# A hybrid decoder step on one core: a ring of two weight chunks in place of three, ten page slots in place of nine

## The chip, the cores and the metric

The kernel runs on one core of a Trainium2 chip. The metric is the device time of one launch in microseconds (us). Five engines are named as in the profile: PE (TensorE) does the matmuls, with PEld for its weight loads; ACT (ScalarE), DVE (VectorE) and POOL (GpSimd) work on tiles; SP (SyncE) issues the transfers, each of which is carried out by the DMA engines.

## What is computed

Two token groups, 512 prompt tokens and 8 x 4 sample tokens (544 columns in all), go through two layers. Cut to what matters here, a layer is:

```
xn = rms_norm(x)
pa, za, b_qkv, zb, c_qkv, zc, m = split(xn @ w_in)            # w_in: 1024 rows
ya = rwkv7_mix(pa) * silu(za)
yb = stick_breaking(b_qkv, paged keys and values) * silu(zb)  # sample: 1024 past positions, 64 pages
yc = dilated_windows(c_qkv) * silu(zc)
merged = sum_i sigmoid(m_i) * (y_i @ w_br_i)                  # i over a, b, c
x = x + merged @ w_out
```

## The kernel before

**Chunks and the ring.** All weights of the projections come through one buffer, `ring`, in chunks of up to 256 columns by 1024 rows (1 MB). The chunks of a layer stand in one list, `CHUNKS`, in the order of use: `proj_a` (7), `proj_b` (6), `proj_c` (27 of 128 columns), `gate` (6), `merge` (24), `out` (4). Chunk n lies in place n % RING. SP loads chunk n as soon as the products of chunk n - RING are complete:

```
if n >= RING:
    sp.wait_ge(products_done, UNITS_AFTER[n - RING])
sp.dma_start(ring[:, n % RING, 0:kts, 0:w], W[source][:, :, c0:c0 + w])
```

SP takes its instructions strictly in the order written; `prefetch` issues the loads of a stage, shifted by RING, so that the first RING chunks of a stage are loaded while the stage before ends.

**Split products.** Most chunks are multiplied in three terms (hi x hi, lo x hi, hi x lo). For that ACT copies the chunk from the ring into `w_hi` (`weights_hi`, line 380) and DVE writes the rest into `w_lo` (`weights_lo`, line 390). Both have two buffers, so the split of a chunk waits, too, for the products of the split chunk two before it. A chunk of 256 columns is two units of 48 matmuls (line 410); a unit fills one of two pairs of PSUM banks, and PE may not begin a unit before the unit two before it was taken out of PSUM.

**The merge.** Twelve pairs of chunks follow each other: an even one from `w_in` (the gate m_i, split products) and an odd one from `w_br_a`, `w_br_b` or `w_br_c` (plain products read from the ring, line 330). A pair is four units. ACT takes the two gate units with a sigmoid (line 2456); DVE multiplies the two branch units by it (line 2500). Behind the sigmoids of pair n, ACT's program has the split of pair n + 2:

```
for n in range(12):
    u = u0 + 11 + 4 * n
    take(u, ACT.Sigmoid)
    take(u + 1, ACT.Sigmoid)
    split.weights_hi(a, 6 + n + 2)
```

In the `gate` stage before it ACT splits a chunk after every second unit, and after the last unit (`j == 10`) the chunk of pair 1. SP's program in the merge is a load per chunk and, in every third turn, a copy of 1.5 MB of the window cache from DRAM to DRAM (`keep_cache`, line 437).

**Out.** Behind the merge ACT splits the second `w_out` chunk, then writes `x_hi`; DVE `w_lo` of that chunk, then `x_lo`. The products of `w_out` go by five token tiles to a chunk; DVE adds each to `x_res` (line 2519), which frees its PSUM unit, and after the five tiles of chunk q it splits chunk q + 2 (q = 0, 1).

**Pages.** The sample group's keys and values are 32 chunks of four pages (1 MB), loaded by `load_pages` (line 1363, four transfers to a chunk, each page number read from a table). Chunk m lies in slot m % NSLOT. Slots 0 to 3 are loaded at the start of the stage, the next ones (`pages_more`) while the prompt's attention runs, and the last three lie in `qkv`, which is free only after that. From then on SP loads one chunk after the other; chunk m waits until chunk m - NSLOT was used.

Of the kernel before, what the change touches and what calls it, by code (L numbers as in the profile page):

```python
# [22 lines left out]
P = 128  # L23
# [4 lines left out]
A_WIDTH, B_WIDTH, C_WIDTH = 512, 512, 384  # L28
# [11 lines left out]
N_PAGES = PAST_LEN // PAGE  # L40
# [19 lines left out]

CW = 256
RING = 3
FIRST_PARTS = 4

# [136 lines left out]
def build(nc, I, O):  # L203
    ctx = ExitStack()
    with ctx:
        uid = [0]

        def sb(name, shape, dt=F32, c=ctx):
            uid[0] += 1
            return c.enter_context(nc.sbuf_tensor(f"{name}_{uid[0]}", shape, dt))  # L210
# [3 lines left out]
        def sem(name):  # L214

            scope, sems = scopes[-1]
            s = scope.enter_context(nc.semaphore(name))
            sems.append(s)
            return s
# [16 lines left out]
        x_split = [sb(n, [P, KT, NT], F32R) for n in ("x_hi", "x_lo")]  # L236
        ring = sb("ring", [P, RING, KT, CW])
        ya = sb("ya", [P, 4, NT])
# [6 lines left out]
        const_in = ctx.enter_context(nc.semaphore("const_in"))  # L245
        weights_in = [sem(f"weights_in{i}") for i in range(RING)]
        products_done = sem("products_done")
# [32 lines left out]
        def load_chunks(sp, first, last):  # L280
            for n in range(first, min(last, len(CHUNKS))):
                source, c0, w, kts = CHUNKS[n]
                if n >= RING:
                    sp.wait_ge(products_done, UNITS_AFTER[n - RING])
                sp.dma_start(ring[:, n % RING, 0:kts, 0:w], W[source][:, :, c0:c0 + w]).then_inc(weights_in[n % RING], 16)  # L285

        def prefetch(sp, stage):
            a, b = PLAN[stage]
            load_chunks(sp, a + RING, b + RING)

# [1032 lines left out]
def stage_stick_breaking(nc, c, e):  # L1323
# [7 lines left out]
    qkv = e.sb("b_qkv", [P, 8 * NT + 5 * B_WIDTH], c=c)  # L1331
# [1 line left out]
    vt = qkv[:, 8 * NT:].rearrange("p (i n) -> p i n", n=B_WIDTH)  # L1333

    NCH, NSLOT = 2 * N_PAGES, 9
    pt_in = e.sem("b_table_in")
    page_in = [e.sem(f"b_page_in{j}") for j in range(NSLOT)]
    new_clear = e.sem("b_new_clear")
# [2 lines left out]
    def slot(m):  # L1342

        i = m % NSLOT
        if i < 4:
            return early_pages[:, i]
        if i < 6:
            return more_pages[:, i - 4]
        n = 4 * B_WIDTH
        return qkv[:, n * (i - 6):n * (i - 5)].rearrange("p (b n) -> p b n", n=B_WIDTH)  # L1350

    def slot_full(eng, m):
        eng.wait_ge(page_in[m % NSLOT], 64 * (m // NSLOT + 1))
# [1 line left out]
    def load_pages(sp, m):  # L1355

        cache, ch = ("cache_b_k", m) if m < NCH else ("cache_b_v", m - NCH)
        half = 4 * N_PAGES * (ch // N_PAGES)
        _, found = nc.values_load_multi_w_load_instructions(
            pages[0:1, half:half + 4 * N_PAGES].rearrange("o (b n) -> o n b", n=N_PAGES)[:, ch % N_PAGES],  # L1360
            engines=[mybir.EngineType.SP], min_val=0, max_val=e.I[cache].shape[1] - 1)
        for j, page in enumerate(found):
            sp.dma_start(slot(m)[:, j, :], e.L[cache][bass.ds(page, 1)].rearrange("a p h d -> p (a h d)")).then_inc(page_in[m % NSLOT], 16)

    def store_tokens(sp, tok, prompt, sample):
        e.store(sp, prompt[e.l, 0].rearrange("(i p) h d -> p i (h d)", p=P), tok[:, 0:TT, :])
        e.store(sp, sample[e.l].rearrange("b t h d -> (b t) (h d)"), tok[0:NDEC, TT, :])
# [15 lines left out]
    with nc.Block() as block:  # L1383
        @block.sync
        def _(sp):
            sp.dma_start(pages[0:1, :], e.I["page_table"].rearrange("b n -> (b n)").unsqueeze(0)).then_inc(pt_in, 16)
            sp.wait_ge(pt_in, 16)
            for m in range(4):
                load_pages(sp, m)
            e.prefetch(sp, "proj_b")  # L1390
            sp.wait_ge(v_ready, 1)
            store_tokens(sp, vt, e.O["b_v_prompt"], e.O["b_v_sample"])
# [108 lines left out]
    c2.close()  # L1501

    more_pages = e.sb("pages_more", [P, 2, 4, B_WIDTH], c=c)

    NQ = 1280
    col = [0, 512, 1024, 896]
# [11 lines left out]
    with nc.Block() as block:  # L1519
        @block.sync  # L1520
        def _(sp):
            for m in range(4, 6):
                load_pages(sp, m)
            sp.wait_ge(k_done, 5)
            store_tokens(sp, kt, e.O["b_k_prompt"], e.O["b_k_sample"])
            e.stores_done(sp)
# [150 lines left out]
    with nc.Block() as block:  # L1677
        @block.sync
        def _(sp):
            for m in range(6, 2 * NCH):  # L1680
                used = m - NSLOT
                if used >= NCH:
                    sp.wait_ge(y_mm, used - NCH + 1)
                elif used >= 0:
                    sp.wait_ge(k_mm, 4 * (used + 1))
                load_pages(sp, m)

        @block.tensor
        def _(pe):
# [11 lines left out]
            def turn_keys(ch):  # L1701
                slot_full(pe, ch)
                for j in range(4):
                    turn(4 * ch + j, [(slot(ch)[:, j, p * P:(p + 1) * P], P) for p in range(4)])
# [18 lines left out]
            for half in range(2):  # L1723
                pe.wait_ge(w_done, half + 1)
                i0 = NKR + 3 * half
                w = zb[half]
                for r in range(2):
                    turn(i0 + r, [(w[:, (4 * r + j) * P:(4 * r + j + 1) * P], P) for j in range(4)])
                turn(i0 + 2, [(w[:, PAST_LEN:NK], NDEC)])
                wait_rounds(i0 + 3)  # L1730
                for page in range(N_PAGES):
                    ch = N_PAGES * half + page
                    slot_full(pe, NCH + ch)
                    for b4 in range(4):
                        R = slice(32 * b4, 32 * b4 + 32)
                        last = pe.matmul(ps[R, 2 * half, :], wT[:, page, R], slot(NCH + ch)[:, b4, :], start=(page == 0), stop=False)
                    if page == N_PAGES - 1:
                        for b4 in range(4):
                            R = slice(32 * b4, 32 * b4 + 32)
                            last = pe.matmul(ps[R, 2 * half, :], wT[0:NDEC, 8, R], vn[:, :], start=False, stop=True)  # L1740
                    last.then_inc(y_mm, 1)
                pe.wait_ge(own_done, half + 1)
                for p in range(4):
                    last = pe.matmul(ps[:, 4 + half, 64 + 16 * p:80 + 16 * p], own[:, p * P:(p + 1) * P], K["rowtoken"][:, :], start=True, stop=True)
                last.then_inc(f_mm, 1)
# [777 lines left out]

STAGES = [stage_norm, stage_rwkv, stage_stick_breaking, stage_windows, stage_output]

# [32 lines left out]
```

## Time and profile before

| | |
|---|---|
| median of 3 runs | 3079.94 us (3079.77 to 3087.85) |
| the profiled execution | 3064.04 us, of it 3062.6 us from the first to the last instruction |
| PE busy | 2605.6 us (85%) |
| DVE / ACT busy | 1220.8 us (40%) / 891.4 us (29%) |
| mean granted TensorE clock | 0.902 |
| `ring` loads of `w_in` | 58 of 1 MB, 5.4 us to landing; 58 of 0.5 MB, 3.9 us |

The busy shares are means over stages with different limits. The profiled execution is 16 us shorter than the median of the runs. The two layers run the same program; in the profile the first merge lies from 1242.6 to 1471.7 us, the second from 2764.9 to 2994.7 us.

### The profile page before, as it was taken

Reading aid. Unit: us, or ns where it says so; the run is one execution under the profiler, and the core shown is the slowest. Engines: PE = TensorE matmul, PEld = TensorE weight load, DVE = VectorE, ACT = ScalarE, POOL = GpSimd, SP = SyncE. Lnnn points to the kernel's source line nnn. Section 1 sums busy time; section 2 is a strip of 40 time slices with the busy share of each in tenths; the row PEclk is TensorE's granted clock in tenths of the full one; section 3 lists DMA queues with packets and bytes.
Section 4 is the critical chain, followed back from the end, with each engine's and each line's share of the span. In section 5 each row is a group of like instructions: output and inputs, shape, how many; then the busy total and the mean of one; then the engine's idle time right before and its main releaser. Section 6 shows DMA issues by size and latency. Waiting matters only on the chain. (4 is left out here: it accounts for less than half of the span.)

```text
span 3062.6 us, 57291 instructions
## 1 busy us (share of the span) xinstructions
PE 2605.6 (85%) x23978; PEld 2262.7 (74%) x23978; DVE 1220.8 (40%) x1856; ACT 891.4 (29%) x1348; POOL 187.1 (6%) x276
## 2 busy tenths in 40 slices
PE   4978988776997779999959889887769978799998
PEld 3878977452997557999958789774539965489998
DVE  4454432231665532222345544322316665322223
ACT  1432023532333522111123321235313435222111
POOL 0012010100111000000000220101001100000000
PEclk9989688897999989999979986898969989899999
DMA  4202432046233083454332034320552230934552
GB/s 135 65 17 71 157 91 92 0 148 210 73 88 105 10 245 117 162 193 174 111 112 69 3 93 138 96 84 1 177 189 77 84 107 1 272 103 163 205 189 85
DMA packets 256947, 345.49 MB, mean 113 GB/s; under 512 B 31800, under 2 KB 215322, under 8 KB 255100
## 3 DMA queue, kind: packets, MB, share of 16 engines
q1 hardware_dynamic: 256684, 341.76, 35.1%
q8 instruction: 192, 3.15, 0.4%
q14 instruction: 71, 0.58, 0.1%
HBM read 322.65 MB, written 102.68 MB: 139 GB/s over the span
## 5 line engine op out<-in xcount | busy, mean ns | idle before, releaser
L410 PE MATMUL ps<-x_hi,w_hi 128*128 128x272 f32 x2656 | 790.7, 298 | 43.1 <-DVE w_lo L390 40.0
L410 PE MATMUL ps<-x_hi,w_lo 128*128 128x272 f32 x2656 | 777.5, 293 | 0.0
L410 PE MATMUL ps<-x_lo,w_hi 128*128 128x272 f32 x2656 | 776.1, 292 | 0.0
L410 PEld LDWEIGHTS ps<-x_hi,w_hi 128*128 128x128 f32 x2656 | 512.0, 193 | 55.0 <-issue 35.9
L410 PEld LDWEIGHTS ps<-x_lo,w_hi 128*128 128x128 f32 x2656 | 512.1, 193 | 1.7
L410 PEld LDWEIGHTS ps<-x_hi,w_lo 128*128 128x128 f32 x2656 | 510.9, 192 | 0.0
L390 DVE TENSOR_TENSOR w_lo<-ring,w_hi 128x2048 fp32r<-128x2048 f32 (+3 forms) x148 | 224.8, 1532 | 389.1 <-ACT w_hi L380 370.7
L380 ACT CAST w_hi<-ring 128x2048 fp32r<-128x2048 f32 (+3 forms) x148 | 188.0, 1290 | 404.7 <-DMA ring<-in_w_in_dram 288.2
L427 PE MATMUL ps<-w_hi,x_hi 128*128 128x256 f32 (+1 forms) x480 | 136.3, 284 | 9.8 <-DVE x_lo L2513 9.8
L427 PE MATMUL ps<-w_hi,x_lo 128*128 128x256 f32 (+1 forms) x480 | 136.6, 285 | 0.0
L427 PE MATMUL ps<-w_lo,x_hi 128*128 128x256 f32 (+1 forms) x480 | 135.6, 283 | 0.0
L2029 DVE RECIPROCAL c_squared<-c_squared 128x544 f32<-128x544 f32 x36 | 127.6, 3545 | 3.0 <-ACT c_squared L1990 3.0
L946 POOL TENSOR_TENSOR inv_lm<-inv_lt,levels 128x256 f32<-128x256 f32 (+1 forms) x82 | 59.8, 758 | 1037.3 <-DVE inv_lt L1001 968.5
L427 PEld LDWEIGHTS ps<-w_hi,x_hi 128*128 128x128 f32 (+1 forms) x480 | 84.0, 175 | 11.5 <-DVE w_lo L390 10.6
L1545 PE MATMUL ps<-b_qkv,k_alone 128*128 128x512 f32 (+3 forms) x128 | 56.5, 606 | 40.6 <-ACT sb L1589 39.2
L2456 ACT ACTIVATE gate<-ps 128x544 f32<-128x544 f32 x70 | 42.8, 622 | 162.4 <-PE ps L410 162.3
L2042 POOL TENSOR_TENSOR c_raw<-c_raw,rot_cos 128x544 f32<-128x544 f32 x36 | 49.4, 1372 | 637.5 <-PE ps L1938 637.5
L427 PEld LDWEIGHTS ps<-w_lo,x_hi 128*128 128x128 f32 (+1 forms) x480 | 84.6, 176 | 0.6
L427 PEld LDWEIGHTS ps<-w_hi,x_lo 128*128 128x128 f32 (+1 forms) x480 | 84.0, 175 | 0.5
L2299 PE MATMUL ps<-ident,c_rows 128*128 128x128 f32 x336 | 60.0, 320 | 26.8 <-DMA c_rows<-in_cache_c_kv_dram 18.7
L1977 ACT ACTIVATE c_raw<-ps,c_norm_w 128x544 f32<-128x544 f32 x36 | 25.8, 716 | 188.8 <-PE ps L1950 94.5
L1545 PEld LDWEIGHTS ps<-b_qkv,k_alone 128*128 128x128 f32 x128 | 31.7, 260 | 65.1 <-issue 30.0
(353 smaller groups left out, 4215.1 us busy)
## 6 DMA issues: line engine op xcount, KB each, us to landing
ring<-in_w_in_dram SPq DMA_DIRECT2D x58, 1024.0 KB, 5.4
c_rows<-in_cache_c_kv_dram SPq DMA_DIRECT2D x40, 768.0 KB, 14.7
ring<-in_w_in_dram SPq DMA_DIRECT2D x58, 512.0 KB, 3.9
out_c_kv_sample_dram<-in_cache_c_kv_dram SPq DMA_DIRECT2D x16, 1524.0 KB, 18.9
pages_early<-in_cache_b_k_dram SPq DMA_DIRECT2D x64, 256.0 KB, 3.3
pages_early<-in_cache_b_v_dram SPq DMA_DIRECT2D x64, 256.0 KB, 3.1
c_rows<-in_cache_c_kv_dram SPq DMA_DIRECT2D x32, 384.0 KB, 11.2
b_qkv<-in_cache_b_v_dram SPq DMA_DIRECT2D x40, 256.0 KB, 3.3
```

The source lines that it names most:

```text
L380: a.copy(self.w[0][:, i % 2, k, 0:w], weights(a, n)[:, k, 0:w]).then_inc(self.w_hi, 1)
L390: v.tensor_tensor(self.w[1][:, i % 2, k, 0:w], weights(v, n)[:, k, 0:w], hi, ALU.subtract).then_inc(self.w_lo, 1)
L410: last = pe.matmul(o[:, half, 0:HALF], self.w[w][:, i % 2, k, c * P:(c + 1) * P], self.x[x][:, k, half * HALF:(half + 1) * HALF], start=(k ...
L427: last = pe.matmul(o[0:m, 0, 0:CHUNKS[n][2]], self.x[x][:, k, t0:t0 + m], self.w[w][:, i % 2, k, 0:CHUNKS[n][2]], start=(k == 0 and j == 0 ...
L946: g.tensor_tensor(lm[0:m, :].rearrange("p (i t) -> p i t", t=c), lt[0:m, :].rearrange("p (i t) -> p i t", t=c), mk, ALU.mult).then_inc(poo ...
L1545: last = pe.matmul(z[:, col[s]:col[s] + wid[s]], kz[:, h % 2, s * P:(s + 1) * P], qT[:, h // 2, s * P:SEQ], start=(s != 3), stop=False, sk ...
L1977: a.activation(halves(raw[n % 2][:, :]), o, ACT.Identity, scale=nw[:, which:which + 1]).then_inc(raw_done, 1)
L2029: v.reciprocal(r[:, :], r[:, :]).then_inc(sin_done, 1)
L2042: g.tensor_tensor(x[:, :], x[:, :], cos[:, :], ALU.mult).then_inc(cos_done, 1)
L2299: last = pe.transpose(ps[:, 6 + i % 2, p * P:(p + 1) * P], slots[n % NSLOT][:, b4, p * P:(p + 1) * P], e.ident[:, :])
L2456: a.activation(halves(gate[:, u % 2]), e.pair(u)[:, :, 0:HALF], func).then_inc(e.products_taken[u % 2], 1)
```

## The change

The ring has two places in place of three, and 8 KB per partition that become free hold a tenth page slot: `pages_more` has three slots in place of two.

```
-RING = 3
+RING = 2
...
-    NCH, NSLOT = 2 * N_PAGES, 9
+    NCH, NSLOT = 2 * N_PAGES, 10
...
-        if i < 6:
+        if i < 7:
             return more_pages[:, i - 4]
         n = 4 * B_WIDTH
-        return qkv[:, n * (i - 6):n * (i - 5)].rearrange("p (b n) -> p b n", n=B_WIDTH)
+        return qkv[:, n * (i - 7):n * (i - 6)].rearrange("p (b n) -> p b n", n=B_WIDTH)
...
-    more_pages = e.sb("pages_more", [P, 2, 4, B_WIDTH], c=c)
+    more_pages = e.sb("pages_more", [P, 3, 4, B_WIDTH], c=c)
...
-            for m in range(4, 6):
+            for m in range(4, 7):
                 load_pages(sp, m)
...
-            for m in range(6, 2 * NCH):
+            for m in range(7, 2 * NCH):
                 used = m - NSLOT
```

On SP at the start of the merge the order before is the following (ISA rows set registers; `w_in` chunks are 128x8x256; the copy is line 437). Each load waits for products: the first `w_br_b` load for those of the first `w_in` chunk, the `w_in` load behind the copy for those of the first `w_br_a` chunk.

```order
L285 DMA ring<-in_w_br_a_dram 128x4x256
L285 ISA
L285 DMA ring<-in_w_in_dram 128x8x256
L285 DMA ring<-in_w_br_b_dram 128x4x256
L437 ISA
L437 DMA out_c_kv_sample_dram<-in_cache_c_kv_dram 48x16384
L285 ISA
L285 DMA ring<-in_w_in_dram 128x8x256
L285 ISA
L285 DMA ring<-in_w_br_c_dram 128x3x256
```

With the change the same place reads:

```order
L285 DMA ring<-in_w_br_a_dram 128x4x256
L285 ISA
L285 DMA ring<-in_w_in_dram 128x8x256
L437 ISA
L437 DMA out_c_kv_sample_dram<-in_cache_c_kv_dram 48x16384
L285 DMA ring<-in_w_br_b_dram 128x4x256
L285 ISA
L285 DMA ring<-in_w_in_dram 128x8x256
L285 ISA
L285 DMA ring<-in_w_br_c_dram 128x3x256
```

The copies keep their places among the waits, and every load has moved by one wait: the `w_in` load ahead of the copy now waits for the products of the first `w_in` chunk, that is for the chunk of its own kind just before it, and no longer for the plain chunk before that. ACT's and DVE's orders are unchanged throughout.

## Rows read from the trace of the kernel before

**Rows 1.** Busy time by engine, first merge: PE, PEld, DVE, ACT, POOL; PEclk, DMA, GB/s.

```profile
1242.60:1471.70 229.10, 226.53 (x1504) 211.62 (x1504) 55.04 (x51) 37.73 (x38) 0.00 (x0) 1.00 0.55 193
```

**Rows 2.** Chain that ended last, second merge: start us, us, what.

```profile
2784.61 0.02 issue
...
2784.77 9.74 DMA ring<-in_w_in_dram
...
2794.59 1.90 ACT w_hi L380
...
2797.16 7.57 PE ps L330 x32
2804.73 12.07 PE ps L410 x96
```

**Rows 3.** SP in order of time, first merge: start us, us of issue, what.

```profile
1255.58 0.64 SPq L437 DMA_DIRECT2D out_c_kv_sample_dram<-in_cache_c_kv_dram  x1
1262.41 0.39 SPq L285 DMA_DIRECT2D ring<-in_w_in_dram  x1
...
1283.09 0.37 SPq L285 DMA_DIRECT2D ring<-in_w_in_dram  x1
...
1414.51 0.37 SPq L285 DMA_DIRECT2D ring<-in_w_in_dram  x1
```

**Rows 4.** ACT in order of time, first merge; in brackets the idle time before.

```profile
1272.79 1.90 ACT L380 CAST w_hi<-ring 128x2048 fp32r<-128x2048 f32 x1 [17.23 <-DMA ring<-in_w_in_dram]
...
1289.25 1.91 ACT L380 CAST w_hi<-ring 128x2048 fp32r<-128x2048 f32 x1 [13.53 <-DMA ring<-in_w_in_dram]
...
1419.80 1.91 ACT L380 CAST w_hi<-ring 128x2048 fp32r<-128x2048 f32 x1 [10.30 <-DMA ring<-in_w_in_dram]
```

**Rows 5.** Busy time by engine and granted clock after two pauses of PE; columns as above.

```profile
607.40:614.40 7.00, 6.76 (x12) 3.32 (x13) 0.00 (x0) 0.09 (x1) 1.18 (x5) 0.55 0.00 0
...
1476.70:1481.70 5.00, 5.00 (x26) 4.98 (x27) 4.29 (x7) 1.20 (x3) 0.00 (x0) 0.60 0.00 0
```

**Rows 6.** ACT, then DVE, in order of time, around the first out stage.

```profile
1471.63 1.90 ACT L380 CAST w_hi<-ring 128x2048 fp32r<-128x2048 f32 x1 [4.88 <-PE ps L330]
...
1492.99 0.41 DVE L2519 TENSOR_TENSOR x_res<-x_res,ps 32x256 f32<-32x256 f32 x1 [2.30 <-PE ps L427]
1494.99 2.29 DVE L390 TENSOR_TENSOR w_lo<-ring,w_hi 128x2048 fp32r<-128x2048 f32 x1 [1.58 <-ACT w_hi L380]
```

**Rows 7.** ACT, then DVE, in order of time, end of the first gate stage.

```profile
1235.10 0.63 ACT L2456 ACTIVATE gate<-ps 128x544 f32<-128x544 f32 x1 [5.39 <-PE ps L410]
...
1241.80 0.73 DVE L2488 TENSOR_TENSOR yc<-yc,gate 128x544 f32<-128x544 f32 x1 [1.90 <-ACT gate L2456]
```

**Rows 8.** ACT, DVE, PE in order of time, ninth unit of the first proj_a.

```profile
115.50 0.71 ACT L655 ACTIVATE pa<-ps,one_minus_mu 128x544 f32<-128x544 f32 x1 [4.04 <-PE ps L410]
...
118.22 2.29 DVE L390 TENSOR_TENSOR w_lo<-ring,w_hi 128x2048 fp32r<-128x2048 f32 x1 [0.68 <-issue]
...
136.88 3.99 PE L633 MATMUL ps<-key_norms,head_spread 8*128 8x272 f32 x8 [3.18 <-DVE b L722]
```

**Rows 9.** ACT in order of time, token units of the first proj_b.

```profile
486.30 0.37 ACT L1455 COPY b_qkv<-ps 128x256 f32<-128x256 f32 x1 [2.48 <-PE ps L427]
```

**Rows 10.** DMA issues of the page; then DVE in order of time, first proj_c.

```profile
ring<-in_w_in_dram SPq DMA_DIRECT2D x58, 512.0 KB, 3.9
...
849.90 0.72 DVE L2016 TENSOR_SCALAR c_squared<-ps 128x544 f32<-128x544 f32 x1 [1.99 <-PE ps L1934]
```

**Rows 11.** First page stage: SP in order of time; then waits of SP and PE there.

```profile
640.70 11.29 SPq L1363 DMA_DIRECT2D b_qkv<-in_cache_b_k_dram  x12
...
751.14 2.06 SPq L1363 DMA_DIRECT2D pages_more<-in_cache_b_v_dram  x4
...
SPq L1359 <- PE ps L1694: 4.6, 9, 0.8
...
PE ps L1736 <- DMA pages_early<-in_cache_b_v_dram: 10.2, 4, 3.3
```

## The prediction

> **What bounds the kernel now.** The page comes first: PE is busy 85% of the span, so a microsecond that PE loses is lost by the kernel unless it lies beside another wait. Then I went stage by stage through those that read the ring and asked how long before its use a chunk lies there. The merge is nearly pure PE: of 229.1 us PE is busy 226.5, at full clock [rows 1]. A chunk of two split units takes 12.07 us, a plain one about 7.5 [rows 2]. In the chain the loads already show: a 1 MB load goes out 0.16 us after the last plain product, and PE waits for the sigmoid behind the split of what it brings; the split chunk of 12 us in between covers all but half a microsecond of that [rows 2]. So the kernel has no spare room in the merge, and the room it has is the very chunk by which the loads now move.
>
> **The merge.** Before, the `w_in` chunk of pair n + 2 is loaded when the plain chunk of pair n is done; now when the `w_in` chunk of pair n + 1 is done. Queued behind it on ACT are the two sigmoids of pair n + 1: ACT's order is unchanged and has the split of pair n + 2 ahead of them. PE's next work, the plain chunk of pair n + 1, needs the PSUM banks that the first sigmoid empties. So PE stands from the last product of each `w_in` chunk until load, split and sigmoid are through. From the chain: 0.16 us to the issue (2784.61 to 2784.77), then X from issue to split, then 2.57 from the split's start to PE (2794.59 to 2797.16) [rows 2]. A stall is X + 2.73.
>
> X depends on the cache copies. With none in flight it is 5.3 (1414.51 to 1419.80), with one issued right behind the load 6.2 (1283.09 to 1289.25), with one issued 6.8 us before the load 10.4 (1262.41 to 1272.79) [rows 3, 4]. In the new order the copies fall in turns 0, 3, 6 and so on, and the exposed loads in the even turns. Of three in a row one therefore has the copy right behind it (6.2), one has the queue to itself (5.3), and one follows a copy that went out 12 us before, at the end of a plain chunk. That last case no row shows; it lies between 5.3 and 10.4, and I take the middle, 7.8, since the older the copy, the less of it is left. Three stalls are 19.3 + 3 x 2.73 = 27.5 us. There are twelve in a layer: eleven for the chunks of pairs 1 to 11 (the first is queued by the gate stage behind its last sigmoid) and one for the first `w_out` chunk. 24 stalls are 8 x 27.5 = 220 us. The waits that the merge has now, 2.6 us a layer [rows 1], go into them: -5.
>
> **The clock.** At the end of the first merge PE paused about 5 us (from the split at 1471.63 [rows 6] to 1476.7), and the next 5 us ran at a granted clock of 0.60 of full, part of them at the 1.2 GHz level: 5 x 0.40 = 2.0 us lost. In another pause's wake 7 us ran at 0.55: 3.15 lost [rows 5]. The new stalls are 8 to 10.5 us long, longer than the first of these, so each should bring the clock down. I take the 2.0 of the same place: 24 x 2.0 = 48 us. The bounds are 0 (the clock holds) and 24 x 3.15 = 76.
>
> The Trainium skill (TensorE: Matmul & The Clock Gate, section "HAM oscillation — how this bites in real kernels") describes such a kernel: its bursts of matmuls are cut apart by waits for DMA, each burst starts again at half rate, and the cost comes once per wait. That speaks against this change beyond the wait itself: by that rule the 48 us belong to the sum, without it the time would be 48 us less. The trace agrees at the one place that is alike, with 0.60 [rows 5].
>
> **Out.** The second `w_out` chunk is now loaded after the last plain product and not before it. ACT's split of it stood ready with that product (1471.63 [rows 6]); now it starts 0.16 + 5.3 us later, and the `x_hi` and `x_lo` that PE waits for stand behind it: +5.5 a layer. Then DVE: between token tiles of the first chunk and of the second it splits the third, ending 4.3 us after the last product of the first (1492.99 to 1494.99 + 2.29 [rows 6]). Now load (5.5), ACT's split (1.9) and its own 2.3 with 0.1 between come first: 9.8, and the tile of the next chunk is freed at 10.2. PE has two pairs of banks and a tile every 2.85 us (0.37 + 2.48 [rows 9]), so it stops at 5.7: a stall of 4.5, twice a layer. Together 14.5 a layer, 29.
>
> **Where the split chunk covers it, and where not.** In the rest of `gate`, `proj_a` and `proj_b` the split of a chunk is ready 9.8 us after the chunk two before it, and PE needs it at 12.07: nothing, with 2.3 us in hand. Three places have something else queued behind it.
> - End of the gate: DVE's split of the first merge chunk stands ahead of the last product with `yc`, which PE waits for. That product now follows the last `w_in` unit, taken at 1235.10, by 9.8 us and not by 6.7 [rows 7]: +3.1 a layer, 6.
> - `proj_a`, ninth unit: DVE's split stands ahead of a chain of some 18 us for which PE waits [rows 8]. It started 2.7 us after the unit (118.22 against 115.50) and now starts after 0.16 + 5.3 + 1.9 + 0.1 = 7.5: +4.8 a layer, 9.5.
> - `proj_b`: ACT takes token tiles behind the split of the last chunk. First tile taken at 7.8 us, wanted at 5.7: +2.1 a layer, 4.
>
> In `proj_c` the chunks are half as large and land in 3.9 us [rows 10]. Behind a value unit DVE's chain comes about 1.6 us later, and DVE has 1.99 us idle before the next norm [rows 10]. I cost it at nothing; if it overran by 1.5 us in each of its nine groups of three units, it were 27 us in both layers.
>
> **Page slots.** From 640.7 to 753.2 us SP issues 26 chunks of pages, 4.33 us each [rows 11]; of this it waits 4.6 us for used slots in the key part, never more than 0.8 at once. So SP's issuing is what limits it, and PE waits for the last chunks of values (10.2 us in four waits [rows 11]). A chunk less in this stretch ends it 4.3 us earlier, and PE's last wait with it: -8.6 in two layers. Bounds: nothing, if slots were what SP waited for, and -20, all of those waits. The early chunk costs SP one more chunk while the prompt's attention runs, where nobody waits for SP.
>
> **The sum.** 220 - 5 + 48 + 29 + 6 + 9.5 + 4 - 8.6 = 303 us. On the profiled execution's 3064 that is 3367. The runs' median is 16 us above that execution, and I expect the same of the changed kernel: 3079.9 + 303 = **3383 us**, near 10% slower.
>
> **Rivals.**
> - **Faster: the ring is free and the pages pay.** A load and its split need 9.8 us and a split chunk gives 12.07; if that held in the merge too, only the pages would be left: 3071, and 3060 with all of PE's waits for values gone. For it: most other stages are of this kind. Against: in the merge the load goes out at the end of the split chunk and not at its start. It decides there: a load would have to be issued 8 us before the chunk's last product. 3 in 100.
> - **The change does nothing measurable**: the stalls are somehow hidden and the pages give too little, 3080. The rows leave no place for that: 2 in 100.
> - **Stalls as told, clock stays up.** Then 3335, and with every X at 5.3 (24 x 8.0 = 193 in place of 220) 3308. For it: PE works at full clock all through the merge [rows 1]. Against: the 0.60 after a shorter pause [rows 5]. 15 in 100.
> - **Copies slow every load.** With all 24 at 10.4, stalls are 315 us and the time 3478; with 3.15 lost to the clock each, 3506. For it: the queue moves 193 GB/s all through the merge [rows 1], and `proj_c` could add its 27. Against: with longer turns the copies have more time to themselves. 15 in 100.
> - **Half of it**: the stalls are there in the merge, but much shorter than the chain says, around 3200. 3 in 100.
>
> **The numbers.** The forecast has 62 in 100; its own range, with the third X between 5.3 and 10.4 (-20 to +21) and the clock at 2.0 to 3.15 a stall (up to +28), is 3360 to 3430. The range for 8 in 10 reaches into the two cases beside it: 3315 to 3455. Faster by over 0.3% (about what a measurement of this kernel can tell from no change): 0.03; within: 0.02; slower: 0.95.
>
> **What the new profile would show.** In the merge, PE in line 330 waiting for ACT's sigmoid 24 times, 8 to 10.5 us each, some 110 us in a layer; ACT's split waiting for the ring's DMA with SP's issue at the end of line 410 and not of line 330; a granted clock under 0.9 there, where it is 1.00 now; SP's pages ending 4 us earlier after the stage's start. I should be wrong if PE started the plain chunks before ACT's split, if the clock stayed at 1.00, or if the half-size chunks made PE wait in `proj_c`.

## The result

The change makes the kernel slower: a median of 3409.67 us (3408.94 to 3414.64, 4 runs) against 3079.86 us (3077.53 to 3087.85) before, 1.107 times the time, with an interval of 1.105 to 1.109. The forecast was 3383 us, slower, in a range of 3315 to 3455.

The profiled execution took 3414.64 us, 350.6 us more than the one before (3064.04). Of the page, the first lines and the granted clock in 40 slices:

```profile
span 3413.2 us, 57291 instructions
PE 2704.6 (79%) x23978; PEld 2329.1 (68%) x23978; DVE 1221.9 (36%) x1856; ACT 889.2 (26%) x1348; POOL 187.1 (5%) x276
PEclk9887798888989898888878976989899898988888
```

The instructions are those of before. PE does the same 23978 matmuls in 99 us more of busy time, at a mean granted clock of 0.863 in place of 0.902; the other 251 us are idle. The two merges, first and second layer (busy time by engine, granted clock, DMA share, GB/s):

```profile
1268.90:1631.90 363.00, 258.36 (x1504) 232.52 (x1504) 56.79 (x53) 36.83 (x38) 0.00 (x0) 0.82 0.35 122
2966.60:3331.70 365.10, 260.93 (x1504) 234.51 (x1504) 56.50 (x52) 36.82 (x38) 0.00 (x0) 0.82 0.35 121
```

Against 229.1 us with PE busy for 226.5 and a clock of 1.00 [rows 1], the same 1504 matmuls take 363: 105 us idle, and 32 us more of busy time at a clock of 0.82. Where the idle time comes from is in SP's and ACT's order at the start of the first merge, the same places as [rows 3] and [rows 4]:

```profile
1283.01 0.37 SPq L285 DMA_DIRECT2D ring<-in_w_in_dram  x1
1283.65 0.65 SPq L437 DMA_DIRECT2D out_c_kv_sample_dram<-in_cache_c_kv_dram  x1
1301.88 0.38 SPq L285 DMA_DIRECT2D ring<-in_w_br_b_dram  x1
1314.07 0.37 SPq L285 DMA_DIRECT2D ring<-in_w_in_dram  x1
1332.11 0.37 SPq L285 DMA_DIRECT2D ring<-in_w_br_c_dram  x1
1332.76 0.57 SPq L437 DMA_DIRECT2D out_c_kv_sample_dram<-in_cache_c_kv_dram  x1
1344.18 0.39 SPq L285 DMA_DIRECT2D ring<-in_w_in_dram  x1
```

```profile
1288.61 1.90 ACT L380 CAST w_hi<-ring 128x2048 fp32r<-128x2048 f32 x1 [21.92 <-DMA ring<-in_w_in_dram]
1290.53 1.28 ACT L2456 ACT_TABLE_LOAD   x1
1291.83 1.14 ACT L2456 ACTIVATE gate<-ps 128x544 f32<-128x544 f32 x2
1319.51 1.90 ACT L380 CAST w_hi<-ring 128x2048 fp32r<-128x2048 f32 x1 [26.55 <-DMA ring<-in_w_in_dram]
1321.32 1.13 ACT L2456 ACTIVATE gate<-ps 128x544 f32<-128x544 f32 x2
1349.57 1.90 ACT L380 CAST w_hi<-ring 128x2048 fp32r<-128x2048 f32 x1 [27.12 <-DMA ring<-in_w_in_dram]
```

From the issue of a `w_in` load (L285) to the cast it is 5.60, 5.44 and 5.39 us: with a copy right behind the load, with no copy near, and with a copy issued 11.4 us before. The other loads that PE waits for, in both merges, agree: 5.3 to 5.6 us with a copy right behind, 5.3 to 5.5 with none near, 5.0 to 5.5 with one 11 us before. The third case is the one that the prediction put at 7.8. The copies show why it leaves no mark: in these two merges they land 11.9 to 12.9 us after their issue, so that one issued 11.4 us ago is nearly through. The two sigmoids, done in one piece ("x2"), stand behind the cast each time. The chain that ended last, second merge, shows what PE does around them:

```profile
2966.41 14.79 PE ps L410 x96
2981.22 0.04 SPq L285
...
2981.36 5.28 DMA ring<-in_w_in_dram
...
2990.69 10.12 PE ps L330 x32
3000.81 12.08 PE ps L410 x96
3012.90 0.04 SPq L285
...
3013.04 5.27 DMA ring<-in_w_in_dram
...
3018.39 1.90 ACT w_hi L380
3020.29 0.53 ACT gate L2456
3020.82 0.14 issue
3020.96 10.34 PE ps L330 x32
```

The chain has left PE's own work: it goes from the last split product to SP's load, its DMA, ACT's cast and its first sigmoid, and back to PE. The plain chunk takes 10.12 us here, where the same one took 7.50 before. Three windows around one of these stalls (columns as above):

```profile
1314.00:1322.00 8.00, 0.00 (x0) 0.00 (x0) 0.50 (x1) 2.49 (x3) 0.00 (x0) 0.66 0.42 131
1322.00:1327.00 5.00, 4.92 (x12) 3.75 (x13) 1.79 (x1) 0.45 (x1) 0.00 (x0) 0.53 0.00 0
1327.00:1332.00 5.00, 5.00 (x24) 4.18 (x23) 1.45 (x2) 0.00 (x0) 0.00 (x0) 1.00 0.00 0
```

PE is idle for 8 us, restarts at 0.53, for the most part the 1.2 GHz level, and is back at 1.00 after 5 us. PE's waits in the whole kernel, the main lines that are new or have grown (us in total, times, longest):

```profile
PE ps L330 <- ACT gate L2456: 197.6, 24, 9.8
...
PE ps L427 <- DVE x_lo L2513: 20.6, 2, 10.4
...
PE ps L427 <- DVE x_res L2519: 16.8, 4, 4.3
...
PE ps L410 <- DVE yc L2488: 9.2, 2, 4.6
...
PE ps L613 <- ACT t L673: 8.6, 4, 3.5
...
PE ps L633 <- DVE key_norms L710: 7.5, 2, 3.9
...
PE ps L1419 <- DVE ya L1472: 6.8, 2, 3.4
...
PE ps L427 <- ACT b_qkv L1455: 4.2, 2, 2.1
```

Before, the first line read:

```profile
PE ps L330 <- ACT gate L2456: 5.5, 7, 1.2
```

The second was 9.8 us in 2 waits, the fourth 3.1 in 2; the others did not stand there. Lines 613 and 633 are in `proj_a`, 1419 and 427 <- `b_qkv` in `proj_b`. Of these four the prediction had the second and the last.

By stretches, both layers together, in the two profiled executions: from the first Silu of the gate to the first cast of `x_hi`, 860.8 us against 585.5 (+275.3, of it +66.3 PE busy: 639.9 against 573.6, and +209.0 idle); `out` from there on +26.9; `proj_a` (ACT's L655, first to last) 109.0 and 109.2 against 95.3 and 95.2, +27.7; `proj_b` (ACT's `b_qkv`, first to last) +20.4; the page stages (first L1667 to first L1977) 128.9 and 131.8 against 135.2 and 135.1, -9.5. That leaves 9.8 us, spread over the stretches between.

### The profile page after: what moved, and what is told of

It is laid out like the page before. It is cut to its first block and busy times, and to the rows that moved or that the text cites. A ratio compares the mean times of both kernels' runs of the same rounds, so it can differ in the third digit from the quotient of the medians.

```text
span 3413.2 us, 57291 instructions
## 1 busy us (share of the span) xinstructions
PE 2704.6 (79%) x23978; PEld 2329.1 (68%) x23978; DVE 1221.9 (36%) x1856; ACT 889.2 (26%) x1348; POOL 187.1 (5%) x276
## 3 DMA queue, kind: packets, MB, share of 16 engines
q8 instruction: 192, 3.15, 0.4%
## 5 line engine op out<-in xcount | busy, mean ns | idle before, releaser
L330 PE MATMUL ps<-yb,ring 128*128 128x272 f32 x256 | 80.7, 487 | 64.9 <-ACT gate L2456 64.9
L330 PE MATMUL ps<-ya,ring 128*128 128x272 f32 x256 | 77.1, 471 | 68.1 <-ACT gate L2456 68.1
L330 PE MATMUL ps<-yc,ring 128*128 128x272 f32 x192 | 68.0, 532 | 64.5 <-ACT gate L2456 64.5
L330 PEld LDWEIGHTS ps<-yb,ring 128*128 128x128 f32 x256 | 61.4, 244 | 82.6 <-issue 66.5
L330 PEld LDWEIGHTS ps<-ya,ring 128*128 128x128 f32 x256 | 59.1, 235 | 84.5 <-issue 69.7
L330 PEld LDWEIGHTS ps<-yc,ring 128*128 128x128 f32 x192 | 50.7, 269 | 80.2 <-issue 66.1
## 6 DMA issues: line engine op xcount, KB each, us to landing
c_rows<-in_cache_c_kv_dram SPq DMA_DIRECT2D x40, 768.0 KB, 15.1
```

The source lines that it names most:

```text
L330: last = pe.matmul(o[:, half, 0:HALF], slot[:, k, c * P:(c + 1) * P], rhs[:, k, half * HALF:(half + 1) * HALF], start=(k == 0), stop=(k == ...
```

## Experiments

The theory was: a load whose buffer is freed by products that directly precede the chunk's need puts itself, the split and the sigmoid behind it on PE's path, 24 times, and the clock pays again each time. The rivals: a slower queue of loads, copies that hold loads up, the page slots, or two buffers being too few however they are released.

**The ring alone.** The kernel before with a ring of two, that is, the changed kernel with the nine slots of before.

```
-RING = 3
+RING = 2
```

> The ring of two alone, with nine page slots as before. If the pages pay what the prediction says (4.3 us a layer, because the issuing of pages sets that stage's end), this is 8 to 10 us above the changed kernel: 3417 to 3420 us. If the tenth slot gives nothing, it equals the changed kernel, 3410. If the tenth slot itself costs, it lies below 3405.

Measured: 3420.61 us, 1.115 of before (1.1125 to 1.1176). Without the tenth slot the page stages take 136.0 and 134.5 us, against 128.9 and 131.8 with it: the slot is worth 9.7 us there. By the medians it is 11 us, by the ratios, each to its own chip's kernel before, 0.8% or 25 us. The traces of all runs settle the size better: in the nine with ten slots the two page stages take 257.1 to 264.5 us together, in the five with nine slots 268.1 to 270.8, 8.3 us less in the mean. The loss is the ring's. A ring of three with ten slots was not tried.

**The late load alone, in the merge.** The kernel before, three buffers and nine slots, but from the third merge chunk to the second chunk of `out` each load waits as if there were two.

```
-            e.prefetch(sp, "gate")
+            e.load_chunks(sp, PLAN["gate"][0] + RING, a0 + 2)
             for n in range(a0, a1):
-                e.load_chunks(sp, n + RING, n + RING + 1)
+                sp.wait_ge(e.products_done, UNITS_AFTER[n])
+                e.load_chunks(sp, n + 2, n + 3)
...
-            e.prefetch(sp, "out")
+            e.load_chunks(sp, a1 + 2, a1 + 4)
```

> Ring of three and nine slots as before, but from the first merge chunk to the second chunk of out each load also waits for the chunk two before it, as with a ring of two. If the merge is the cost, as the prediction has it, the 24 stalls of 8.2 us, the clock behind them and the later x_hi come back in this kernel alone: 135 us a layer, 3080 + 270 = 3350 us (3335 to 3365), and what is left of the changed kernel's loss, some 60 us, lies in the other stages. If the loss came from a ring that is too small everywhere, this would be under 3250.

Measured: 3330.59 us, 1.0846 (1.0827 to 1.0864), 258.6 us over the kernel before on that chip. PE waits for the gate as in the changed kernel:

```profile
PE ps L330 <- ACT gate L2457: 199.3, 24, 9.5
```

So it is when the loads go out, not the number of buffers, that costs, and the merge is most of it: from the first Silu to `x_hi` the two layers take 851.7 us against 585.5 before, 266.2 of the 275.3 that this stretch loses in the changed kernel. The 270 us that were expected came nearly whole; the 3350 started from a median of 3080, and the kernel before took 3072.02 on this chip.

**The clock alone.** The changed kernel with 60 needless matmuls behind each `w_in` chunk of the merge, so that PE works while it would wait; they write a bank that nothing reads.

```
+                    for _ in range(60):
+                        pe.matmul(ps[:, 4, 0:HALF], split.x[0][:, 0, 0:P], split.x[0][:, 0, 0:HALF], start=True, stop=True)
```

> The changed kernel with 60 matmuls more behind every gate chunk of the merge, into a PSUM bank that nobody reads: work that is added, with the outputs as before. At 0.125 us each they take 7.5 us, less than the stall of 8.2. If the clock's fall behind a stall is what makes the plain chunks longer (31 to 34 us a layer), they return to full clock and the time falls by 60 to 66 us, to 3345 to 3350. If the plain chunks are longer for another reason (the load that lands beside them, say), the time stays at 3410 or rises.

Measured: 3362.74 us, 1.0948 (1.0929 to 1.0968). PE's wait for the gate, and the stretches from the first Silu to `x_hi`:

```profile
PE ps L330 <- ACT gate L2458: 24.2, 24, 2.3
```

```profile
1200.20:1608.80 408.60, 383.76 (x2704) 366.04 (x2702) 74.51 (x68) 53.49 (x54) 0.00 (x0) 0.99 0.36 122
2876.80:3283.70 406.90, 383.82 (x2705) 365.98 (x2703) 74.51 (x68) 53.58 (x55) 0.00 (x0) 0.98 0.36 122
```

815.5 us in place of 860.8, at 0.99 and 0.98 in place of 0.85. More matmuls in less time: only PE's idle time was filled, and the stretch became 45 us shorter. The 24 plain chunks, together 60.0 us longer in the changed kernel than before, are now 7.9 us longer: 52 us are the clock's by experiment. Of these, 7 are lost again, since the needless matmuls (24 x 7.5 us) and what PE still waits come to more than the 197.6 us of the stalls. The granted clock was not wholly up: a short wait was left behind the needless matmuls, and around the longest, at the first plain chunk (1288 to 1292), it was 0.67. The expectation, that all 60 to 66 us would return, was too high.

**The order on ACT and DVE.** The changed kernel with the merge's splits behind the sigmoids, in place of ahead of them, and `out`'s second split behind `x_hi`. The split now belongs to the chunk that PE needs next.

```
...
                 take(u + 1, ACT.Sigmoid)
-                split.weights_hi(a, 6 + n + 2)
+                split.weights_hi(a, 6 + n + 1)
...
-            for i in range(20, 22):
+            for i in range(19, 22):
...
+                        if s == 0:
+                            split.weights_lo(v, 6 + 3 * jj + i + 1)
                     u += 4
-                    split.weights_lo(v, 6 + 3 * jj + i + 2)
...
+            split.weights_lo(v, 19)
```

> The changed kernel with ACT's split of a merge chunk placed one pair later in its program, behind the sigmoids that it held up (and DVE's after the first branch unit, and the split of the second out chunk behind x_hi). If the order on ACT makes the stall, as the prediction has it, PE now waits only for what load, split and DVE's part (9.9 us from the end of a gate chunk) exceed the plain chunk (7.35 or 5.5): 2.5, 2.5 and 4.4 us in place of 8.2, and the clock falls seldom: 3410 - 190 - 11 = some 3210 us (3190 to 3240). If the load itself is the stall, whatever stands behind it, the time stays above 3350.

Measured: 3251.56 us, 1.0587 (1.0556 to 1.0618). Slower than expected, and PE's waits tell why only in part; the plain chunk now runs during the load, and PE waits for the split behind it:

```profile
PE ps L410 <- DVE w_lo L390: 109.6, 30, 8.2
```

In the kernel before this line was 40.0 in 8, elsewhere; so 22 new waits took 69.6 us, 3.2 each, as expected. But a pair took 23.8 us (from cast to cast), and a split chunk of 12.07, a plain one of 7.35 and the wait of 2.7 are 22.1. Windows of 2 us around one of the pauses (1286.03 to 1288.72):

```profile
1286.00:1288.00 2.00, 0.03 (x1) 0.00 (x0) 1.62 (x1) 0.29 (x1) 0.00 (x0) 1.00 0.29 98
1288.00:1290.00 2.00, 1.28 (x7) 1.28 (x8) 1.30 (x2) 0.00 (x0) 0.00 (x0) 0.80 1.42 524
1290.00:1292.00 2.00, 2.00 (x11) 2.00 (x10) 0.00 (x0) 0.00 (x0) 0.00 (x0) 0.50 0.19 65
1292.00:1294.00 2.00, 2.00 (x16) 2.00 (x16) 0.00 (x0) 0.00 (x0) 0.00 (x0) 0.84 0.63 204
1294.00:1296.00 2.00, 2.00 (x19) 2.00 (x18) 0.00 (x0) 0.00 (x0) 0.00 (x0) 1.00 0.01 1
```

From the first Silu to `x_hi` the two layers take 698.8 us in place of 860.8, so more than half of the 275 us lost there (162) was not the late load as such but what stood in line behind it on ACT and DVE.

**`proj_a` and `out`.** Two places were tried singly, each in the changed kernel: `proj_a`'s splits one unit later on ACT and DVE, behind the sigmoids that PE waits for,

```
-                if s % 2 == 0:
+                if s % 2:
                     split.weights_hi(a, s // 2 + 2)
...
-                if s % 2 == 0:
+                if s % 2:
                     split.weights_lo(v, s // 2 + 2)
```

> The changed kernel with proj_a's splits (ACT's w_hi and VectorE's w_lo of the next chunk) one unit later in the two engines' program, behind the sigmoids and copies that TensorE waits for. No computation is changed. Theory: of the 13.8 us a layer that proj_a lost, the most is TensorE waiting for ACT's and VectorE's small work that stands behind a split whose chunk has not arrived; with the split behind it 11 to 14 us a layer come back: 3382 to 3390 us. Rival, proj_a's loss is the chunks' own lateness: the wait moves from the small work to w_lo and the time stays at 3405 to 3412 us.

and DVE's splits of `out`'s third and fourth chunk behind the second token tile of the next chunk:

```
-                split.weights_lo(v, 20 + q)
+                    if i == 1 and q:
+                        split.weights_lo(v, 19 + q)
```

> The changed kernel with VectorE's w_lo of out's third and fourth chunk two token tiles later in its program (behind the second tile of the chunk after, in place of behind the last tile of its own). No computation is changed. Theory: the two waits of 4.2 to 4.4 us a layer of TensorE for a token tile that VectorE adds (x_res) only after a w_lo whose chunk has not arrived are gone, and with the clock 11 to 13 us a layer: 3384 to 3390 us. Rival, w_lo is then late for its own products, and the wait moves there: 3400 to 3410 us.

Measured: 3384.18 us, 1.1004 (1.0987 to 1.1021), and 3384.52 us, 1.1012 (1.0994 to 1.1031). `proj_a` takes 96.2 and 95.9 us in place of 109.0 and 109.2, and PE's waits for L673 and for `key_norms` are gone; from `x_hi` to the next layer's `proj_a` it is 111.0 us in place of 123.8, and 66.5 in place of 79.8 behind the second, with no wait for `x_res`. Both as expected: 26 us each in these stretches (25 by the medians, 20 and 18 by the ratios), and no wait moved to the splits.

**The release.** The ring of two stays, but a load no longer waits for the products of a chunk that is split: those read `w_hi` and `w_lo`, not the ring. It waits for DVE's `w_lo`, the last reader of the buffer.

```
+        split_of = {}
...
-                if n >= RING:
+                if n - RING in split_of:
+                    of, i = split_of[n - RING]
+                    sp.wait_ge(of.w_lo, of.ready(i))
+                elif n >= RING:
                     sp.wait_ge(products_done, UNITS_AFTER[n - RING])
...
+                split_of.update({n: (self, i) for i, n in enumerate(chunks)})
```

> The changed kernel (two chunks in the ring, ten slots), but SyncE's load of a chunk into a ring buffer no longer waits for the products of the plain chunk that was there: it waits for VectorE's w_lo of that chunk when the chunk is one that is split (all those whose w_hi and w_lo are made), and for the products only after a w_br chunk, which the products read from the ring itself. No computation is changed. Theory: the time lost is in the place where the ring's buffer comes free, after the products, and not in there being two buffers; TensorE's waits for ACT's gate (197.6 us, 24 of them) go, since w_hi and w_lo of the next pair are made while the pair's products run, and the clock comes back with them. Left over may be a few us a layer where the 1 MB load still stands behind a cache copy: 3070 to 3095 us. Rival, two buffers are too few for the rate of loads: the waits stay at 100 us or more, 3200 us and more. Rival, the copies slow the loads behind them by 3 us in 4 turns a layer: 3095 to 3110 us.

Measured: 3148.80 us, 1.0246 (1.0232 to 1.026). Most of the loss is gone, yet the expectation is missed by 54 us: PE still waits 63.1 us for the gate, in 8 waits. SP's issues and ACT's casts of two neighbouring turns:

```profile
1277.07 0.37 SPq L290 DMA_DIRECT2D ring<-in_w_br_c_dram  x1
1277.72 0.57 SPq L443 DMA_DIRECT2D out_c_kv_sample_dram<-in_cache_c_kv_dram  x1
1278.47 0.80 SPq L290 DMA_DIRECT2D ring<-in_w_in_dram  x1
1303.53 0.37 SPq L290 DMA_DIRECT2D ring<-in_w_br_a_dram  x1
1304.08 0.37 SPq L290 DMA_DIRECT2D ring<-in_w_in_dram  x1
1304.72 0.53 SPq L443 DMA_DIRECT2D out_c_kv_sample_dram<-in_cache_c_kv_dram  x1
```

```profile
1293.58 1.90 ACT L386 CAST w_hi<-ring 128x2048 fp32r<-128x2048 f32 x1 [23.34 <-DMA ring<-in_w_in_dram]
...
1311.38 1.90 ACT L386 CAST w_hi<-ring 128x2048 fp32r<-128x2048 f32 x1 [14.86 <-DMA ring<-in_w_in_dram]
```

With a copy just ahead of the `w_in` load, issue to cast is 15.1 us; with the copy just behind it, 7.3. Where no copy is near it is 7.5 and 7.6 in this merge (loads at 1258.12 and 1323.34), so the 7.3 against the 5.4 of the changed kernel goes with the `w_br` load 0.55 us ahead, not with the copy. The earlier release lets both loads go at once, and a copy falls between them in four turns of a layer. I had allowed 3 us for that. The next run moves the copies behind `w_in` loads alone:

```
-                if (n - a0) % 3 == 0:
-                    e.keep_cache(sp, 2, [(n - a0) // 3])
+                p = (n - a0) // 2
+                if (n - a0) % 2 == 0 and p % 3 < 2:
+                    e.keep_cache(sp, 2, [p // 3 * 2 + p % 3])
```

> The kernel of the run before this one (a load waits for w_lo of the chunk that was split), and SyncE issues the cache copies of the merge behind w_in loads alone, not behind w_br loads; the same copies in all. No computation is changed. Theory: with the waits gone, the tenth slot's earlier pages (about 8 us by the two layers, 11 us by the run with nine slots) remain, and so does the shorter queue of copies: 3060 to 3072 us, so faster than the kernel before by 0.3 to 0.6 per cent. Rival, a ring of two leaves some wait in proj_a, proj_b or out that three buffers hide: 3075 to 3090 us. Rival, the copies' place makes no difference: the same time as the run before this one within 5 us.

Measured: 3069.51 us, 0.9987 (0.9973 to 1.0). That is 79 us less: the eight waits (63 us), and 16 us more, 2 a wait. The clock is the nearest cause, though not shown for all of it: PE's busy time fell by 10.4 us (2619.0 to 2608.6). No wait of PE for the gate is listed any more, and `proj_a` (95.3 us) is as before. So two buffers carry this kernel. It gained next to nothing on the kernel before; PE's wait for `x_lo` was still 10.4 us a layer, against 4.9 there.

The copies' new place with the three buffers and nine slots of before:

> The kernel before (three chunks, nine slots) with the cache copies of the merge behind w_in loads alone. No computation is changed. Theory: three buffers hide a load behind a copy for the most part; its merge has about 5 us of waits in both layers together, so 3071 to 3078 us, the same as before. Rival, what the run with two buffers and moved copies had gained came from the copies and not from the tenth slot: 3066 us or less.

Measured: 3074.30 us, 1.0011 (1.0001 to 1.0022): no gain there, as expected. And the two buffers with `out`'s second split behind `x_hi` and `x_lo`:

```
-                split.weights_hi(a, 6 + n + 2)
+                if n < 11:
+                    split.weights_hi(a, 6 + n + 2)
...
-            for i in range(20, 22):
+            for i in range(19, 22):
...
-                    split.weights_lo(v, 6 + 3 * jj + i + 2)
+                    if 3 * jj + i < 11:
+                        split.weights_lo(v, 6 + 3 * jj + i + 2)
...
+            split.weights_lo(v, 19)
             v.wait_ge(x_in, 16 * 5)
```

> The run with w_lo as the release and the copies behind w_in loads, and in addition the split of out's second chunk (ACT's w_hi, VectorE's w_lo) behind the casts of x_hi and the differences x_lo. No computation is changed. Theory: what that run had lost against the kernel before was out's start, TensorE's wait for x_lo of 10.4 us in place of 5.1 a layer, since the second out chunk comes later with two buffers and its split stood ahead of x_hi; with it behind, 5 us a layer come back: 3056 to 3062 us, 0.4 to 0.6 per cent under the kernel before. Rival, the split moved behind is late itself and out's second chunk waits for it as long: 3066 to 3074 us.

Measured: 3049.51 us, 0.9931 (0.9917 to 0.9945), faster than both kernels by little but clear of the noise, and faster than I expected. PE's wait for `x_lo`:

```profile
PE ps L433 <- DVE x_lo L2522: 5.0, 2, 2.5
```

It is 2.5 us a layer where the kernel before had 4.9. Last, both orders in the kernel before, and on the same chip the fastest kernel once more:

> The kernel before (three chunks, nine slots, load waits for the products) with the same two orders as the fastest run so far: the cache copies behind w_in loads, and the split of out's second chunk behind x_hi and x_lo. No computation is changed. Theory: of the 0.69 per cent that two buffers with the earlier release gain, the part that the orders give (about 5 us of TensorE's waits for x_lo in both layers) is had with three buffers too, and the page slots' part (7 to 9 us) is not: 3064 to 3072 us. Rival, all of the gain is the orders': 3050 to 3056 us, and the ring of two with its tenth slot is worth nothing by itself.

> The run with the earlier release, copies behind w_in loads and out's second split behind x_hi once more, on the same chip as the kernel before with the same two orders, so that the two can be compared directly. Theory: 7 to 15 us under that kernel, 0.992 to 0.995 of the kernel before. Rival: the same as that kernel within 4 us.

Measured: 3068.21 us, 0.9978 (0.9965 to 0.9991), and 3049.60 us, 0.992 (0.9899 to 0.9941): 18.6 us apart by the medians, where I expected 7 to 15. By the middle values the orders give a quarter to a third of the gain; the rest, some 14 to 19 us, comes with the earlier release and the tenth slot. No run parts these two, but the two traces do: the page stages take 257.1 us against 268.1 (by the means of all runs the slot is worth 8.3), and the stretches from the first Silu to `x_hi` 564.8 against 571.9.

## Why the prediction was nearly right

**The merge.** The mechanism held as told: 24 waits in line 330 for ACT's sigmoid, loads at the end of line 410, a clock of 0.82. The sum for the stretch up to `x_hi` was 220 - 5 + 48 + 6 + 11 (the `x_hi` part of "Out") = 280 us, and 275.3 came. That it fits so well is luck: two terms inside were wrong by nearly as much in opposite ways. The stalls were 197.6 us, not 220: the third X, "I take the middle, 7.8", was 5.4, so the lower bound, 5.3, was right, and the 6.2 for a copy right behind the load was 5.3 to 5.6. The trace of before could have said so: in its two merges the copies land 12.4 to 14.4 us after their issue, so one issued 12 us before has little left to move. Only the first stall of a merge was longer (9.8 us), since ACT's table load, 1.28 us, now lies in it. The clock cost 66 us in this stretch, not 48. The 24 plain chunks took 60.0 of them, 2.5 a stall in place of 2.0 and within the bounds of 2.0 to 3.15; most of the rest, 3.7 us, went to the two split chunks behind the wait at the end of the gate, which the prediction charged with no clock. The 2.0 came from a pause of 5 us, a mild case for stalls of 8. The rule of the Trainium skill (TensorE: Matmul & The Clock Gate, section "HAM oscillation — how this bites in real kernels"), a cost once per wait, is borne out: each of the 24 plain chunks behind a wait took 1.8 to 3.0 us longer than before, and the needless matmuls took 52 of these 60 us away.

**Out.** The step for `x_hi` was right: PE's wait for `x_lo` grew by 5.4 a layer, forecast 5.5. The two DVE stalls were 4.2 to 4.3 us against 4.5. But I charged them no clock, and the stretch behind `x_hi` lost 13.5 a layer for 9: the term left out is 4.5 us, 2.3 a stall (PE's busy time there grew by 4.9).

**`proj_a`.** The failed step is "PE needs it at 12.07: nothing, with 2.3 us in hand", with "three places have something else queued behind it". I had found the ninth unit, and DVE's split there started 7.3 us after the unit (forecast 7.5). PE met the delay at the start of the chain behind that split and not at its end: a new wait of 3.8 us for `key_norms`, with the old one for `b` (L722) 0.2 shorter, so 3.6 us a layer where I had 4.8. What I missed are the sigmoids (L673) behind ACT's split, for which PE waits 4.3 us a layer, and the clock behind all of these waits: PE is busy 6.0 us a layer longer. 13.8 us a layer came, 27.7 in all, and 9.5 were forecast; the run with the splits one unit later gave back 12.8 and 13.3.

**`proj_b`.** 4 us were forecast and 20.4 came. The wait that I had, ACT's first token tile (L1455), came at 2.1 us a layer as forecast. The same step failed as in `proj_a`, something queued behind a late split: PE waits 3.4 us a layer for DVE's `ya` (L1472) and 1.2 for ACT's `gn_squares` (L1448), and is busy 6.9 us longer in both layers together. The earlier release takes most of it back (86.1 and 87.0 us; 94.9 and 95.0 in the changed kernel; 86.3 and 83.3 before), and the waits in L1419 and for L1455 are gone with it, so it is the lateness of the loads; the waits were not tried singly.

**The rest.** The end of the gate came out as told, 4.6 us in place of 1.5. `proj_c` lost nothing (ACT's `c_raw`, first to last, 201.7 us in both). The pages gave 9.5 us, forecast 8.6, and the run with nine slots lost as much; by the means of all traces it is 8.3.

The sum of terms was 303 us and the profiled executions differ by 350.6: `proj_a` and `proj_b` are 35 us of the difference, `out` behind `x_hi` 9, and 10 lie between the stretches that I looked at. That the median was only 27 us over the forecast is partly luck: I added the 16 us by which the median of before stands over its profiled execution, and the changed kernel's profiled execution stands 5 us over its own median.

The rival "copies slow every load" was wrong here, since no copy fell closer than 11 us ahead of a load that PE waits for, and came true for some loads in another kernel, where the release let the loads bunch up around a copy.

## What to carry to other kernels

Before a ring is made shorter, look at which event frees a buffer: if it is the work just ahead of the next use, everything queued behind the load on the in-order engines joins the critical path; freeing it at its last reader, with the copies moved, made the ring of two enough here. Then walk each engine's order for small work behind a late split, in every stage: each of these stalls cost its length and some 2 to 3 us of clock on top here. And put big copies behind the load that is waited for, not ahead of it.

## What the runs showed of the hardware

A DRAM-to-DRAM copy of 1.5 MB lands 11.9 to 12.9 us after its issue in the changed kernel's merges. In the run with the earlier release, one issued 0.75 us ahead of a 1 MB load in the same queue doubled that load's time from issue to use, to 15.1 us from 7.3 to 7.6 without it (in each case with a `w_br` load just ahead). In the changed kernel a copy issued 0.64 us behind a load (5.3 to 5.6 us) or 11 us ahead of it (5.0 to 5.5) left no mark beside the loads with none near (5.3 to 5.5).
